# Where VectorE makes the second half of the keys: end of a head's first slot, or inside its second

**Profile.** One profiled execution on the slowest core, in us unless ns is written; L12 is line 12 of the kernel. 1 busy time (PEld: TensorE's weight loads), 2 busy tenths in 40 slices (PEclk: granted clock), 3 DMA queues, 4 the chain that ended last, 5 costly groups with the idle time before them and its releaser, 6 DMA issues.

```text
span 987.5 us, 21203 instructions; the slowest of 8 cores (968.4 to 987.5 us)
## 1 busy us (share of the span) xinstructions
PE 853.4 (86%) x6698; PEld 484.3 (49%) x6698; DVE 611.5 (62%) x1293; ACT 518.3 (52%) x1008; POOL 253.6 (26%) x388
## 2 busy tenths in 40 slices
PE   1378998889899997998997999889997998699996
PEld 1244756455556655654554455445554554344442
DVE  3275576666667767745776566754665565566654
ACT  2276748485968768446554355534553454222221
POOL 2161020304131341324233332320332333311000
PEclk9999899889999999999998999879999999899998
DMA  8987032325374364523354133622353566749643
GB/s 163 218 234 151 17 72 76 88 74 133 96 159 91 87 124 121 136 70 125 97 122 126 47 97 96 162 57 65 97 110 105 99 132 145 186 146 109 225 145 112
DMA packets 80088, 116.40 MB, mean 118 GB/s; under 512 B 6458, under 2 KB 64350, under 8 KB 77936
## 3 DMA queue, kind: packets, MB, share of 16 engines
q1 hardware_dynamic: 69600, 88.29, 31.2%
q0 software_dynamic: 9232, 26.24, 16.8%
q10 hardware_dynamic: 1152, 0.52, 0.2%
HBM read 105.46 MB, written 35.81 MB: 143 GB/s over the span
## 4 chain that ended last, share of the span: by engine, by line
PE 57%; DVE 11%; DMA 10%; issue 10%; ACT 6%; POOL 3%; SPq 1%; DVEq 0%; another core or an unknown queue 0%; ACTq 0%; POOLq 0%
DMA oCs<-arena 5%; DMA arena<-xp 4%; PE bC L544 4%; PE bA L544 3%; PE bD L2224 3%; PE bA L2224 3%; PE bD L544 3%; PE bB L2224 3%; PE bC L2224 3%; PE bB L544 3%; PE bC L1500 2%; PE bA L1500 2%; PE bD L1500 2%; PE bB L1500 2%; DVE mixT L919 2%
## 5 line engine op out<-in xcount | busy, mean ns | idle before, releaser
L1930 DVE SCALAR_TENSOR_TENSOR arena<-arena,gbc,bUT 128x514 f32<-128x514 f32 x60 | 44.8, 746 | 65.2 <-PE bUT L1593 65.0
L1942 DVE SCALAR_TENSOR_TENSOR arena<-arena,gbc,bUT 128x512 f32<-128x512 f32 x64 | 47.5, 742 | 58.4 <-PE bUT L1614 58.3
L1794 ACT ACTIVATE arena<-arena 128x256 bf16<-128x256 f32 x64 | 26.6, 416 | 75.4 <-DVE arena L1935 75.4
L490 POOL TENSOR_TENSOR arena<-arena 64x1024 bf16<-64x1024 bf16 x8 | 15.1, 1885 | 193.5 <-DVE arena L1023 193.5
L1486 POOL TENSOR_TENSOR arena<-arena 128x4 f32<-128x4 f32 (+1 forms) x20 | 18.8, 941 | 141.9 <-DVE arena L1996 141.9
L544 PE MATMUL bC<-hT,wbuf 128*128 128x512 bf16 (+1 forms) x216 | 49.7, 371 | 5.6 <-DVE mixT L1175 2.7
L995 DVE SCALAR_TENSOR_TENSOR arena<-arena,bUT 128x128 f32<-128x128 f32 x120 | 41.6, 347 | 19.1 <-PE bUT L594 8.6
L1431 POOL CAST arena<-arena 128x512 bf16<-128x512 f32 x64 | 39.7, 620 | 49.8 <-DMA arena<-sC 49.8
L1456 POOL TENSOR_TENSOR mixT<-arena 128x512 bf16<-128x512 f32 (+1 forms) x40 | 38.7, 987 | 53.2 <-DVE arena L2145 53.2
L808 ACT ACTIVATE arena<-arena 128x128 bf16<-128x128 f32 x128 | 44.6, 394 | 13.0 <-DVE arena L995 10.1
L544 PE MATMUL bA<-hT,wbuf 128*128 128x512 bf16 (+1 forms) x200 | 44.3, 359 | 6.5 <-DVE hT L218 2.5
(11 more groups left out here) (489 smaller groups left out, 2186.1 us busy)
## 6 DMA issues: line engine op xcount, KB each, us to landing
arena<-sC SPq DMA_DIRECT2D x64, 256.0 KB, 2.7
oCs<-arena SPq DMA_DIRECT2D x64, 256.0 KB, 2.9
mixT<-rsd SPq DMA_DIRECT2D x8, 1056.0 KB, 6.9
wbuf<-xp SPq DMA_DIRECT2D x16, 512.0 KB, 4.2
wbuf<-w_h POOLq DMA_DIRECT2D x12, 512.0 KB, 6.6
ohs<-arena SPq DMA_DIRECT2D x6, 1024.0 KB, 5.1
arena<-xp SPq DMA_DIRECT2D x10, 512.0 KB, 12.3
hT<-w_out POOLq DMA_DIRECT2D x8, 512.0 KB, 10.2
```

The costliest lines, as they stand in the source:

```text
L1930: e.scalar_tensor_tensor(out=Cst, in0=Cst, scalar=gbc[:, 4 * (j - 1) + i, hm:hm + 1], in1=U, op0=ALU.mult, op1=ALU.add)._wait_ge(s["mU_p"] ...
L1942: e.scalar_tensor_tensor(out=Cin[r % 3], in0=Cin[r % 3], scalar=gbc[:, 16 + b, hm:hm + 1], in1=bUT.rearrange("p (a b) -> p a b", a=2)[:, : ...
```

**Old kernel.**

| | us |
|---|---|
| time, median of 3 executions (984.45 to 1038.06) | 985.91 |
| profiled execution, its own time | 989.06 |
| its span, slowest core (cores 968.4 to 987.5) | 987.5 |
| PE busy, share of span | 853.4 (86%) |
| DVE busy | 611.5 (62%) |
| ACT busy | 518.3 (52%) |
| POOL busy | 253.6 (26%) |
| L919 DVE, 16 times: shortest, median, longest | 1.211, 1.254, 5.094 |
| ACT L756 (tanh) waiting for L919, 7 times, in total | 36.9 |
| head 6: end of the masked scores (DVE L1031), first slot's last on DVE | 363.81 |
| head 6: first state copy (DVE L992) starts | 364.10 |
| head 2: second gate copy (DVE L1188) starts, lasts | 193.28, 0.67 |
| head 2: query projection (PE L544, bank bB) starts | 196.43 |

**Computes.**

```python
f = lb + (1.0 - lb) * sigmoid(hf); logf = log(f)
k = -expm1(logf)                              # 1 - f
def step(S, inp):                             # per chunk of tokens
    G = cumsum(lfc, axis=1)
    A = einsum('bthk,btjhk,bjhk->bhtj', qc, decay, kc)
    o_intra = einsum('bhtj,bjhv->bthv', A, vc)
    o_inter = einsum('bthk,bhkv->bthv', qc * exp(G), S)
    kdec = kc * exp(GL[:, None] - G)
    S_new = exp(GL)[..., None] * S + einsum('bjhk,bjhv->bhkv', kdec, vc)
y_h = head_rms(o_h) * g * silu(hz)
```

**Change tried.** In the first seven heads the second `dve_h_kt` moves from the second slot (u == 1), where it stood behind the state updates and the mix product, to the end of the first slot (u == 0), behind the masked scores. The last head's is untouched. Nothing else differs, and no semaphore count changes.

```diff
@@ dve_h
                     if h:
                         dve_h_states(e, h - 1, 1)
-                if u == 1 and h < 7:
-                    dve_h_kt(e, h, 1)
                 if n == 37:
                     dve_m_bufT(e)
...
                 dve_h_kdt(e, n)
                 dve_h_At(e, n)
+                if u == 0 and h < 7:
+                    dve_h_kt(e, h, 1)
             dve_m_k(e, 0)
```

**Predicted.** TensorE was taken to bound the HGRN heads. Head 2's 3.0 us of waits less 0.85 us of delay gave 2.2 us, and 985.9 - 2.2 gave 983.7, say 984 us, range 979.5 to 989.

**Effect.** Run time stayed within half a per cent, down by 0.39%.

The changed kernel takes 981.25 us (median of 20 executions) against 985.78 us for the kernel before (20 executions): ratio 0.9961, 95% interval 0.9943 to 0.9979, or 3.8 us less by the ratio. (Executions in which a die ran at a clearly lower granted clock are left out of the ratio.) The sum had given 2.2 us.

A forecast was written before the change was run, and what follows sets the result against it.

The forecast's parts named there:

- The sum: Whole kernel: 3.0 us of TensorE waits removed in head 2 less 0.85 us of new delay, a net gain of 2.2 us.
- three waits of TensorE: Head 2: TensorE's waits of 1.61, 0.67 and 0.74 us, 3.0 us in all, go once the keys are requested earlier.
- a delay of 0.85 us: Head 2: gate copies now come behind the keys, so the query projection reusing their bank starts some 0.85 us late.
- Heads 3 to 6: Keys requested 2 us earlier still end near 367.6 (head 6), updates near 369.3; no gain or loss on TensorE.
- The term put at 0: Head 1: counted with heads 3 to 6 as gaining and losing nothing on TensorE.
- The feared loss: Six heads: state updates, 3.5 us later, exposed by the 1 to 1.5 us margin lacking on some cores; about 991 us.

**Why the prediction was right, and where it missed.**

**Main cause.** While GpSimd decays the sample states (3.60 us) or multiplies the finished head (4.21 us), a VectorE operation whose operands all lie in SBUF, such as the keys or a small gate operation, is held up: the trace shows it as busy from its start, but it ends only after GpSimd's has. In head 1 a gate operation of 0.23 us took 2.29 us that way, and in head 2 the keys, 1.28 us of work, took 5.09 us. The keys' new place lets one hold-up serve for both in head 1, and puts the keys ahead of the second GpSimd operation in head 2. That shortened the stretch to head 1's mark (one GpSimd operation that occurs once per head, in its last slot) by 1.31 us (48.42 to 47.11) and the one from there to head 2's by 2.35 us (48.48 to 46.13), out of 3.8 us in the whole time (ratio 0.9961, interval 0.9943 to 0.9979). With the keys in their old place and only GpSimd made to wait for them in those two heads, the stage from head 0 to head 7 lost 5.6 us, from 297.86 to 292.30: the cost is the hold-up, and the new order is one way around it.

The Trainium skill, page "SBUF — State Buffer", section "SBUF: two separate sides", calls the port pair of VectorE and GpSimd an exclusive lock, taken for a whole instruction by whichever starts first, and names VectorE operations with two SBUF inputs or in a two-port mode as its takers. The traces agree: the keys, with two SBUF inputs, ended 1.14 to 1.16 us after GpSimd's operation each of the 256 times that they started inside one, on the eight cores of six kernels; copies out of PSUM took 0.67 us inside it; and with the keys waiting first the multiplication took 5.26 us and not 4.21. The small gate operation has one SBUF input and a column of scalars; in which mode it ran no trace here shows, only that it was held.

**Head 2: the waits right, the clock left out.** The forecast had three waits of TensorE, 1.61, 0.67 and 0.74 us, go, and a delay of 0.85 us come, because two gate copies now stand behind the keys and empty a bank that the query projection needs: 2.2 us net. The three went, the projection starts 0.84 us later (5.49 against 4.65 us after the decay's start), and the first projection of the next slot comes 10.80 us after the decay's start and not 13.01: 2.21 us. But head 2, from its decay to its mark, became 2.96 us shorter. The other 0.7 us is TensorE's clock. Behind the three waits, in which TensorE was busy for only 0.76 of 3.00 us (core 1), the granted clock fell to its lower level, 1.2 GHz, for part of the next microseconds, and eight matmuls took 2.58 us and not 1.89. In head 2 it fell so on all 16 cores of the two kernels with late keys there (the one before, and the one with the early place in the other heads only), and on none of the 32 cores of the other four. That the waits brought it down is inferred from this; no run varied them alone. With the gate copies put ahead of the keys the delay of 0.84 us was gone.

**Heads 3 to 6: right.** The keys were said to be asked for earlier and yet to end with the decay, the state updates to move 3.5 us later, and the outputs to stay. In head 6 the updates ended 6.31 us after the decay's start (6.5 forecast) and the output matmuls started at 8.09 us, before at 8.08. The early place in all heads but 1 and 2 left the stage at 298.07 us (297.86 before).

**Head 1: wrong.** "So heads 1 and 3 to 6 should gain and lose nothing on TensorE" was read off head 6 and carried over to head 1. Head 1 is not like head 6: behind its first slot VectorE has three gate operations of its own, one of which was held up by the decay ahead of the state updates and the keys. TensorE waited 0.41 us for the state copies and 1.33 us for the SiLU there; after the change 0 and 0.80 us. The term put at 0 was 1.31 us at head 1's mark; 0.60 us of it was lost again between the mark and head 2's decay, where more of TensorE's matmuls ran at the lower clock (14.99 to 15.59 us), so it was worth 0.7 us net. With the early place in heads 1 and 2 alone both stretches came out at the changed kernel's 47.11 and 46.14 us, so these two heads are all of it. The sum is 2.2 for the waits of head 2, 0.7 for the clock behind them and 0.7 for head 1, or 3.6 us. The stage gave 3.45, and the interval of the whole time reaches from 2.1 to 5.6 us less.

**The number.** 984 us against 981.25 us lies well inside the range of 979.5 to 989 us, but so does the 985.78 us of the kernel before. The gain itself was forecast at 2.2 us and measured at 3.8, and what it lacked was head 1 and the clock.

**The feared loss** was that the state updates, 3.5 us later in six heads, would show on TensorE's path. In heads 3 to 6 they did not. In head 1 they were not free: where GpSimd waits instead and they come first, TensorE does not wait for the SiLU behind them, and the stretch is 46.24 and not 47.11 us.

**What to carry to other kernels.**

Where GpSimd and VectorE both work on SBUF, look for instructions whose length in the trace jumps (0.23 to 2.29 us, 1.28 to 5.09 us) and end with the other engine's: that is a wait which no list of waits shows. Ask a slow VectorE operation before GpSimd's next one starts, or better, let GpSimd wait where it has slack; put operations that read PSUM, which passed here (0.67 us inside GpSimd's 3.60), ahead of those that are held. Where TensorE waits for long, look at the granted clock behind the wait as well: here 3.0 us of waits were followed by matmuls at the lower clock, which cost 0.7 us more. And read every head or tile that carries extra instructions by itself, since a typical one doesn't speak for it.

**What the runs showed that was not expected.**

- A VectorE operation on 64 x 16 numbers can cost 2.29 us in place of 0.23 when GpSimd is in a long one; that a tiny operation is held like a large one was missed in the forecast.
- Two semaphore waits on GpSimd, which is busy for 26% of the span, shortened the stage by 5.6 us where the new order on VectorE gave 3.45.
- Head 2 gained more than its waits, 2.96 us against 2.21, as the granted clock no longer fell behind them.
